# Waiting buffers for each next expert's first two weight units, for all sixteen experts instead of those up to the eighth

### What does this kernel compute?

```python
def expert_choice(h, w_router, w_gate, w_up, w_down):
    B, T, D = h.shape
    C = EC_FACTOR * T // N_EXPERTS
    aff = jax.nn.softmax(jnp.einsum('btd,de->bte', h, w_router).astype(jnp.float32), axis=-1)
    gsel, idx = lax.top_k(aff.transpose(0, 2, 1), C)
    xs = jax.vmap(lambda hb, ib: hb[ib])(h, idx)
    hid = jax.nn.silu(jnp.einsum('becd,edf->becf', xs, w_gate)) * jnp.einsum('becd,edf->becf', xs, w_up)
    ye = jnp.einsum('becf,efd->becd', hid, w_down) * gsel[..., None].astype(h.dtype)
    return jax.vmap(lambda yb, ib: jnp.zeros((T, D), yb.dtype).at[ib.reshape(-1)].add(yb.reshape(-1, D)))(ye, idx)
```

### What was edited?

The relays serve experts 1 to 15, so that units 0 and 1 are loaded straight into the ring for expert 0 alone. SyncE's loop follows from the same constant, as do the counts of the semaphores of the relays. ScalarE's second loop, without the copies, is dropped.

```diff
@@ -64,7 +64,7 @@
 FIRST = 0
 PICK_LOAD = 8
 RELAYS = 2
-RELAY_END = 9
+RELAY_END = EXPERTS
 RELAY = KD // 2
 PAIR = 2
 
@@ -1305,10 +1305,6 @@
                         relay_copy(e + 1, r)
                     silus(e)
                     pick_next(e)
-                with nc.Fori(RELAY_END - 1, EXPERTS - 1, engines=[mybir.EngineType.Activation], hint_back_edge=True,
-                             head_slot={mybir.EngineType.Activation: 0}) as e:
-                    silus(e)
-                    pick_next(e)
                 silus(EXPERTS - 1)
```

### What did one profiled run look like?

The page is one execution under the profiler, slowest core; times in us unless marked ns, Lnnn a source line. Parts: engine busy times, 40 slices in busy tenths (PEclk is TensorE's granted clock), DMA queues, the critical chain, the costliest instruction groups (busy, mean ns, idle before and its releaser), DMA issues.

```text
span 1756.5 us, 71159 instructions
## 1 busy us (share of the span) xinstructions
PE 1628.6 (93%) x27953; PEld 1280.1 (73%) x27953; DVE 816.5 (46%) x2574; ACT 592.2 (34%) x2311; POOL 396.3 (23%) x2169
## 2 busy tenths in 40 slices
PE   6999989998999999999879999899889999999995
PEld 3555447546999999998745554664489999999994
DVE  2199868244324233332344996842723332323233
ACT  2200147334645432121131012762455564221211
POOL 2200000001433334342310000000124343433332
PEclk9999999999999999999979999999999999999997
DMA  9446750218999999999953511420599999999993
GB/s 348 143 145 239 263 202 2 108 72 310 406 416 419 416 422 422 422 422 421 410 205 135 189 61 50 167 96 24 219 356 418 418 418 419 422 422 422 422 422 141
DMA packets 105834, 502.07 MB, mean 286 GB/s; under 512 B 6391, under 2 KB 6744, under 8 KB 64794
## 3 DMA queue, kind: packets, MB, share of 16 engines
q1 hardware_dynamic: 101476, 488.96, 69.7%
q0 software_dynamic: 3328, 10.88, 1.9%
q10 hardware_dynamic: 950, 1.25, 0.2%
HBM read 494.76 MB, written 6.31 MB: 285 GB/s over the span
## 4 chain that ended last, share of the span: by engine, by line
PE 72%; DMA 16%; DVE 7%; ACT 2%; issue 2%; SPq 1%; POOL 0%; DVEq 0%; POOLq 0%; ACTq 0%
PE ps L974 24%; PE ps L718 15%; DMA weight_ring<-in_w_up_dram 12%; PE ps L992 11%; PE ps L856 7%; PE ps L752 4%; PE ps L597 2%; DVE neg_m L1581 2%; DMA weight_ring<-in_w_down_dram 1%; DMA weight_ring<-in_w_mod_dram 1%; PE ps L800 1%; DMA qk<-in_x_sample_dram 1%; PE ps L662 1%; ACT weight_ring L1172 1%; DVE v_sb L1742 1%
## 5 line engine op out<-in xcount | busy, mean ns | idle before, releaser
L974 PE MATMUL ps<-v_sb,weight_ring 128*64 128x80 f32 x16384 | 580.8, 233 | 17.3 <-DMA weight_ring<-in_w_gate_dram 6.3
L974 PEld LDWEIGHTS ps<-v_sb,weight_ring 128*64 128x64 f32 x16384 | 570.9, 138 | 26.8 <-DMA weight_ring<-in_w_gate_dram 9.0
L992 PE MATMUL ps<-v_sb,weight_ring 128*64 128x80 f32 x8192 | 293.9, 233 | 26.3 <-DVE v_sb L1742 21.5
L992 PEld LDWEIGHTS ps<-v_sb,weight_ring 128*64 128x64 f32 x8192 | 286.7, 138 | 33.5 <-DVE v_sb L1742 26.6
L718 PE MATMUL ps<-mix,weight_ring 128*128 128x128 f32 (+1 forms) x976 | 271.7, 439 | 2.1 <-ACT mix L1082 1.2
L1275 ACT ACTIVATE v_sb<-mix 128x8 f32 x1520 | 183.6, 205 | 225.0 <-PE ps L974 140.9
L1768 DVE TENSOR_TENSOR qk<-qk,v_sb 128x8 f32 x1520 | 212.3, 195 | 96.9 <-issue 94.3
L1903 POOL COPY v_sb<-mix 128x8 f32 x1040 | 145.7, 199 | 445.9 <-PE ps L974 382.4
L1916 POOL TENSOR_TENSOR qk<-qk,v_sb 128x8 f32 x1040 | 202.2, 236 | 166.6 <-DVE v_sb L1757 163.5
L718 PEld LDWEIGHTS ps<-mix,weight_ring 128*128 128x128 f32 x976 | 148.2, 194 | 123.4 <-issue 120.5
L1493 DVE SCALAR_TENSOR_TENSOR weight_ring<-u_gate,conv_cols,weight_ring 128x655 f32<-128x655 f32 x240 | 195.3, 899 | 0.0
(11 more groups left out here) (203 smaller groups left out, 1311.2 us busy)
## 6 DMA issues: line engine op xcount, KB each, us to landing
weight_ring<-in_w_down_dram SPq DMA_DIRECT2D x64, 2048.0 KB, 19.6
weight_ring<-in_w_gate_dram SPq DMA_DIRECT2D x48, 2048.0 KB, 19.4
weight_ring<-in_w_up_dram SPq DMA_DIRECT2D x48, 2048.0 KB, 20.6
weight_ring<-in_w_mod_dram SPq DMA_DIRECT2D x24, 2048.0 KB, 8.8
weight_ring<-in_w_in_dram SPq DMA_DIRECT2D x20, 1024.0 KB, 8.2
spare<-in_w_gate_dram SPq DMA_DIRECT2D x32, 512.0 KB, 12.0
weight_ring<-in_w_out_dram SPq DMA_DIRECT2D x4, 2048.0 KB, 9.7
rope_sb<-in_w_gate_dram SPq DMA_DIRECT2D x16, 512.0 KB, 12.3
```

The costliest lines, as they stand in the source:

```text
L974: last = nc.tensor.matmul(ps[c * HALF:(c + 1) * HALF, 2 * (i % 2) + f // BLK, f % BLK * CAP:(f % BLK + 1) * CAP], w[:, kk, paired(f, c * H ...
L992: last = nc.tensor.matmul(ps[c * HALF:(c + 1) * HALF, 4 + d // BLK, d % BLK * CAP:(d % BLK + 1) * CAP], w[:, kk, paired(d, c * HALF, HALF) ...
```

### How long did it take before?

| what | before |
|---|---|
| time, median of 3 runs (lowest to highest) | 1759.39 us (1757.71 to 1761.19) |
| the profiled execution: its own time, its span | 1758.26 us, 1756.5 us |
| TensorE (PE) busy | 1628.6 us, 93% |
| ScalarE (ACT) busy | 592.2 us, 34% |
| moved by DMA, mean rate | 502.07 MB, 286 GB/s |
| chain that ended last | PE 72%, DMA 16%, DVE 7%, ACT 2% |
| expert phase, layer 0 and layer 1 | about 416 to 873 us, 1270 to 1728 us |

### What was predicted before the run?

The prediction took the saturated weight stream to bound the end of each expert phase. From 1759.4 us it added 4.0 us for the pieces' lower rate and subtracted 0.7 us for the switch: 1762.7 us, range 1759.0 to 1766.0 us.

### What happened to the run time?

New time over old: 1.0132, so slower.

| | before | after |
|---|---|---|
| median (lowest to highest) | 1759.39 us (1757.71 to 1761.35) | 1782.9 us (1779.03 to 1784.82) |
| ratio, 95% interval | | 1.0132 [1.0118, 1.0145] |
| profiled execution: time, span | 1758.26, 1756.5 us | 1779.03, 1777.2 us |
| expert phase, layer 0 (first gate matmul to the end of the last down matmul) | 416.1 to 873.0: 456.9 us | 413.5 to 878.7: 465.2 us |
| expert phase, layer 1 | 1269.6 to 1727.8: 458.2 us | 1279.0 to 1748.3: 469.3 us |

The change costs 23.5 us. 19.4 us of the 20.7 us between the two profiled spans lie in the two expert phases (8.3 and 11.1 us). The rate of the stream is the one forecast: after, the windows in the stretch where the relays are new show 417 and 418 GB/s, where the kernel before has 422 GB/s.

A forecast was written before the change was run, and what follows sets the result against it.

The forecast's parts named there:

- What bounds the phase: Late in each layer's expert phase the weight stream sets pace and end, 29.8 us per expert; TensorE needs less and follows.
- The last unit to land is the same one: End of each expert phase: still the last expert's second down unit; more waiting weights can't end a saturated stream earlier.
- The lower rate of the pieces, 418 against 422 GB/s: Weight stream, seven more experts per layer: 210.7 us instead of 208.7 us, costing 2.0 us per layer, 4.0 us in all.
- The saved switch between the orders, 0.7 us: Change between two loading orders: removing its 11 us slice at 409 GB/s saves some 0.35 us per layer, 0.7 us in all.
- ScalarE's copies beside the path: Eight more copies per expert raise ScalarE's busy time from 6.5 to about 15.9 us of 29, without making silus late.
- The single loop as nothing: Program loops: the smaller loops after the change were counted as nothing.
- The strongest way to the other side: 418 GB/s belongs to the early stretch where TensorE's pace frees buffers, so only the switch is saved: 1758.7 us.

### Why was the prediction wrong?

The change loads the first two weight units of the next expert early, as eight pieces of 512 KB that wait in spare buffers (the relays) until ScalarE copies them into the ring, for experts 1 to 15 and no longer only for experts 1 to 8 (counted from 0). An expert has six units: 0 to 3 gate and up, 4 and 5 down.

The time forecast was 1762.7 us with a range of 1759.0 to 1766.0 us; 1782.9 us were measured. The direction held, the size was 3.3 us against 23.5 us.

**What bounds the phase: right for the pace, not for the end.** The forecast said that late in a phase the weight stream sets the pace, 29.8 us per expert against less for TensorE, and with it the end. The pace is so: with the change, from 620 us on, TensorE stops for weights in every expert but the last, one turn every 30.1 us, and the transfers are saturated in both kernels (DMA share 1.01 before, 1.02 after). The end is not.

**"The last unit to land is the same one" was true, and what was built on it was the wrong step.** The forecast took the phase to end when the last transfer has landed, so that only the rate of the stream counted. That holds only if TensorE takes the units in the order in which they come, as it did in the kernel before for the last experts: it ended 4.65 us, one unit of work, behind the last landing. With the waiting pieces kept up to the last expert, the transfers of the next expert's units 0 and 1 always stand ahead of the current expert's units 2 to 5. TensorE then stops for unit 2 (1.4 us) and unit 3 (0.3 us) of every expert while two later units lie ready, and when its last stop is over, at 836.5 us in the first layer, it has nine units of work left and the stream only six to bring. It ends 12.5 us behind the last landing: 7.9 us per layer that no rate explains, 15.8 us in all. This is the main cause. The kernel before never paid it because it went back to the order of need after the eighth expert: the two units in hand then let TensorE run some four and a half experts without a stop for weights (643 to 768 us), 27.6 us each while the stream needed 29.8 us, and by then it was waiting for the unit that lands again.

What shows it: with as many pieces of the same size and as many ScalarE copies, but the transfers of the later experts in the order of need, the kernel took 1765.22 us, 1.0026 [1.0011, 1.0042] of before, against 1.0132 with the order of the change, and TensorE again ended one unit of work behind the last landing. With the pieces kept up to expert 11, so that four experts are left to catch up in, it took 1762.06 us (1.0015); with only one expert left, 1772.12 us (1.0063), and TensorE ended 9.5 us behind the last landing. A rule of one price for each expert with waiting pieces doesn't fit these. By the ratios, experts 9 to 11 cost 2.6 us in both layers together, experts 12 to 14 a further 8.4 us, and expert 15 alone some 12 us, 3.5 us of which may be the wait told of below.

**The lower rate of the pieces, 418 against 422 GB/s: right.** The forecast had 2.0 us per layer, 4.0 us in all. The kernel with the pieces and copies in the order of need is 4.6 us slower than before, with an interval of about 2 to 7 us, its phases by 2.4 and 2.0 us. In the changed kernel itself the last landing, counted from the start of the phase, came 0.4 us later in the first layer and 3.2 us later in the second, 3.6 us in all.

**The saved switch between the orders, 0.7 us: the sign was wrong.** The 11 us slice at 409 GB/s is real, but the switch is what gave TensorE its lead back. I counted a dip of a third of a microsecond in the stream and didn't look at what TensorE did behind it.

**ScalarE's copies beside the path: right** in the order of the change (in the kernel with the order of need, as many copies and the pieces together cost 4.6 us). It hangs on the pieces arriving early: asked for behind the current expert's units, they held ScalarE for up to 20.2 us at a time ahead of the silus, and the kernel took 1953.34 us.

**The single loop as nothing: right.** The changed kernel with ScalarE's loop split in two took 1783.57 us, against 1782.9 us.

**The strongest way to the other side** (the low rate belongs to the early stretch and not to the pieces) didn't happen: the changed kernel shows 417 to 418 GB/s in every window of 30 us from 650 to 770 us, where the kernel before has 421 to 422 GB/s, and the kernel with the pieces in the order of need has 418 GB/s there too.

The Trainium skill, "Perfetto Trace Analysis", section Identifying Performance Opportunities, says that the same gap repeating on the engine that should be busy can mean too few buffers for the next tile. Here the gap of 1.4 us and 0.3 us repeats every 30.1 us in the kernel with the most buffers in use and is gone, in the same windows, from the kernel that has fewer; what was short was the right unit, not room.

The sum: 15.8 us for the order and 4.6 us for the pieces and copies make 20.4 of the 23.5 us between the medians. The two profiled executions are 20.7 us apart, and there the parts can be read one by one: TensorE's later end behind the last landing is 15.7 us, the later last landing in the two phases 3.6 us, and the stretch between the phases 3.7 us longer; against these the first phase began 2.6 us earlier, and 0.3 us are left. Most of the 3.7 us is one wait of TensorE on ScalarE in the attention of layer 1, 3.5 us where it was 0.4 us. It is there in every kernel that keeps the waiting pieces up to the last expert (400.2 to 400.8 us between the phases) and in no other (395.8 to 397.4 us), and the runs don't explain it. The begin of the first phase is scatter as far as can be told: it lies between 413.5 and 417.5 us over the kernels here, and 414.0 us with the pieces kept up to expert 11. So may be part of the 3.2 us in the second layer, whose first expert took 34.9 us instead of 32.7 us: it took 34.9 us with the pieces kept up to expert 11 too, and 31.3 us with them up to expert 14.

### What carries over to other kernels?

When a stream of loads is saturated, don't only ask how many bytes and at what rate: write down the order in which units land beside the order in which they are used. In this kernel the units fetched ahead of ones that were needed sooner were paid for by the consumer, TensorE, at the end of the phase, as work left over after the last landing. Fetching them early was worth its price at the start of a phase: with the waiting pieces for one expert only, the queue was all but empty for 12 us there and the kernel took 1770.34 us. It has to stop early enough for the consumer to catch up: here the lag of 7.9 us over the 2.2 us that one expert gives back, four experts before the end.

### What did the runs show of the hardware?

The cost of smaller transfers in a full queue was small here. Where a third of the weights came as pieces of 512 KB the stream ran at 418 GB/s, with units of 2 MB alone at 422 GB/s, at a DMA share of 1.02 and 1.01. The Trainium skill, "DMA: Bandwidth & Descriptors", section Bandwidth, has 78% of the peak rate for a transfer of 1 MB and 97% for 16 MB, timed over one transfer issued from GpSimd; the runs here, with several transfers queued behind one another from SyncE, lose 1% of the rate of 2 MB units with a third of the bytes in pieces of 512 KB.

Issuing one transfer behind another can take long when much is queued. In the changed kernel, from 735 to 752 us, the issue of one piece takes 2.1 to 3.6 us on SyncE, with 17 to 24 us from issue to landing; in the kernel before, around 451 to 457 us with 9 to 11 us to landing, one took 0.33 us. Bytes in flight alone don't make it: single units of 2 MB, issued 5 us apart at 822 to 832 us in the kernel before, took 0.37 us each with 25 us to landing. What does wasn't tried. The rate of the stream didn't suffer from it, but everything behind it in SyncE's program waits as well.

In all three kernels whose relays reach the last expert (the changed one, the one with the other order of issue and the one with two loops on ScalarE) TensorE waits 3.5 to 3.9 us for ScalarE at one place in the attention of layer 1; the others have 0.2 to 0.4 us there or nothing that the profile lists. The change's trace has ScalarE idle for 3.00 us there, waiting for nothing that the profile shows:

```profile
1112.21 0.79 ACT L1172 ACTIVATE weight_ring<-ps,neg_m 128x640 f32<-128x640 f32 x1 [0.73 <-DVE neg_m L1577]
...
1116.09 0.79 ACT L1172 ACTIVATE weight_ring<-ps,neg_m 128x640 f32<-128x640 f32 x1 [3.00 <-issue]
```

So it belongs to the price of the change, though that code wasn't touched. Why it comes with relays to the last expert wasn't tried and stays open.
